# The first quarter's SiLU behind S2 in place of behind A12, and the even groups' conditioning turns behind S1

**Trace summary.** One profiled execution on the slowest core, in us unless ns is written; L12 is line 12 of the kernel. 1 busy time (PEld: TensorE's weight loads), 2 busy tenths in 40 slices (PEclk: granted clock), 3 DMA queues, 4 the chain that ended last, 5 costly groups with the idle time before them and its releaser, 6 DMA issues.

```text
span 1288.2 us, 16432 instructions; the slowest of 8 cores (1273.6 to 1288.2 us)
## 1 busy us (share of the span) xinstructions
PE 1191.0 (92%) x6053; PEld 989.8 (77%) x6053; DVE 863.0 (67%) x1137; ACT 512.3 (40%) x781; POOL 369.3 (29%) x266
## 2 busy tenths in 40 slices
PE   5799999999999999999999999999999889988986
PEld 3287887788887878787787888888888877866765
DVE  4577766667666557564656557758796557888775
ACT  7363212223132213212223533433565346667664
POOL 0114341524424253332416146346250100000000
PEclk9999999999999999898989999999999999998998
DMA  9712443434344454554538976656653523488994
GB/s 281 234 41 64 131 137 86 144 102 131 106 108 139 124 164 116 163 152 139 152 116 262 293 220 208 200 174 192 196 169 89 174 82 112 131 282 279 285 318 144
DMA packets 132900, 213.91 MB, mean 166 GB/s; under 512 B 9812, under 2 KB 60372, under 8 KB 132820
## 3 DMA queue, kind: packets, MB, share of 16 engines
q1 hardware_dynamic: 132624, 212.78, 54.7%
q10 hardware_dynamic: 164, 0.06, 0.0%
q0 software_dynamic: 32, 0.02, 0.0%
HBM read 187.04 MB, written 25.78 MB: 165 GB/s over the span
## 4 chain that ended last, share of the span: by engine, by line
PE 67%; DVE 11%; DMA 9%; ACT 4%; issue 4%; POOL 3%; SPq 1%; DVEq 0%; ACTq 0%; POOLq 0%
PE ps L725 21%; PE ps L727 20%; PE ps L726 20%; DMA g_scr<-a 4%; DMA strip<-in_w_ffn_out_dram 2%; DVE slo L1927 2%; PE ps L856 2%; DVE late_acc L1801 1%; DMA ada<-in_w_ada_dram 1%; POOL a L2155 1%; PE ps L1078 1%; ACT w_high L1226 1%; POOL raw L2155 1%; DVE w_low L1601 1%; ACT shi L1425 1%
## 5 line engine op out<-in xcount | busy, mean ns | idle before, releaser
L1601 DVE TENSOR_TENSOR w_low<-raw,w_high 128x512 fp32r<-128x512 f32 x172 | 136.6, 797 | 147.1 <-ACT w_high L1226 139.2
L1226 ACT ACTIVATE w_high<-raw 128x512 fp32r<-128x512 f32 x172 | 106.5, 630 | 309.2 <-PE ps L727 188.1
L1927 DVE TENSOR_TENSOR slo<-strip,shi 128x1024 fp32r<-128x1024 f32 x118 | 145.7, 1263 | 30.0 <-ACT shi L1425 29.6
L725 PE MATMUL ps<-W2H,gH 128*128 128x512 f32 x385 | 150.6, 391 | 2.3 <-DVE gL L1630 1.6
L727 PE MATMUL ps<-W2H,gL 128*128 128x512 f32 x385 | 149.9, 389 | 0.0
L726 PE MATMUL ps<-W2L,gH 128*128 128x512 f32 x385 | 149.9, 389 | 0.0
L1425 ACT ACTIVATE shi<-strip 128x1024 fp32r<-128x1024 f32 x118 | 122.6, 1057 | 48.9 <-PE ps L727 27.8
L2161 POOL TENSOR_TENSOR raw<-raw 128x512 f32<-128x512 f32 x21 | 37.3, 1775 | 362.1 <-DVE w_low L1601 362.1
L725 PE MATMUL ps<-Ch,w_high 128*128 128x256 f32 x352 | 99.5, 283 | 0.6 <-DVE w_low L1601 0.6
L727 PE MATMUL ps<-Ch,w_low 128*128 128x256 f32 x352 | 99.4, 282 | 0.0
L726 PE MATMUL ps<-Cl,w_high 128*128 128x256 f32 x352 | 99.3, 282 | 0.0
(11 more groups left out here) (345 smaller groups left out, 2949.6 us busy)
## 6 DMA issues: line engine op xcount, KB each, us to landing
late_w<-in_w_ada_dram SPq DMA_DIRECT2D x112, 256.0 KB, 3.3
graw<-g_scr SPq DMA_DIRECT2D x77, 320.0 KB, 3.4
raw<-in_w_ffn_in_dram SPq DMA_DIRECT2D x22, 1024.0 KB, 8.4
strip<-in_w_ffn_in_dram SPq DMA_DIRECT2D x44, 512.0 KB, 12.3
g_scr<-a SPq DMA_DIRECT2D x77, 256.0 KB, 3.7
w2raw<-in_w_ffn_out_dram SPq DMA_DIRECT2D x66, 256.0 KB, 3.8
strip<-in_w_in_dram SPq DMA_DIRECT2D x32, 512.0 KB, 4.7
strip<-in_w_ffn_out_dram SPq DMA_DIRECT2D x22, 512.0 KB, 13.0
```

The source lines that it names most:

```text
L725: pe.matmul(out, lh, rh, start=start, stop=False, skip_group_check=shared)
L1226: act.activation(w_high[j % SLOTS][:, :, :], block_of(op, g), ACT.Copy).then_inc(w_hi, 1)
L1601: dve.tensor_tensor(w_low[j % SLOTS][:, :, :], block_of(*OPS[j]), w_high[j % SLOTS][:, :, :].bitcast(F32), ALU.subtract).then_inc(w_lo, 1)
L1927: dve.tensor_tensor(slo[split_of(p)[0]][:, :], strip[raw_of(p)[0]][:, :], shi[split_of(p)[0]][:, :].bitcast(F32), ALU.subtract).then_inc(s ...
```

**Timings so far.**

- time, median of 3 runs: 1304.38 us (1294.78 to 1385.47)
- the profiled execution, its own time: 1289.98 us
- its span (slowest core): 1288.2 us
- TensorE busy: 1191.0 us, 92% of the span
- VectorE busy: 863.0 us, 67%
- ScalarE busy: 512.3 us, 40%
- GpSimd busy: 369.3 us, 29%
- TensorE granted clock, cores: 0.967 to 0.976 of full
- TensorE busy from 200 to 600 us: 96.88, 97.31, 94.41 and 94.14 us of each 100 us
- TensorE granted clock in the same stretches: 0.98, 1.00, 0.97, 0.93

**Computes.**

```python
mod_lat = (silu(c) @ w_ada + b_ada).reshape(b, 9, D_MODEL)          # D_MODEL = 1024
mod_ctx = (silu(c_ctx) @ w_ada + b_ada).reshape(1, 9, D_MODEL)

def swiglu(h, w_in, w_out):
    hu = h @ w_in
    a, u = hu[..., :D_FF], hu[..., D_FF:]                           # D_FF = 2816
    return (silu(a) * u) @ w_out

x   = x   + 0.5 * gate1 * swiglu(adaln_norm(x,   g_ffn1, mod_lat, 0), w_in, w_out)
ctx = ctx + 0.5 * gate1 * swiglu(adaln_norm(ctx, g_ffn1, mod_ctx, 0), w_in, w_out)
# then: gated mixers (windowed attention, Fourier mixing), a second FFN, a final RMSNorm
```

**Modification.** Three conditions change. ScalarE issues the SiLU of a11 for even groups at the list position of S2 in place of A12, except for group 0, and still waits for the same product (A12) and the same store. TensorE issues the turns of even groups behind S1 in place of S2, and VectorE adds their bias at S3 in place of S1.

```diff
@@ TensorE, the loop over OPS @@
                 mm.then_inc(w_used, 1)
-                if op == "S2" and g in TURN_AT:
+                if g in TURN_AT and op == ("S2" if g % 2 else "S1"):
                     late_turn(TURN_AT[g], g)
@@ ScalarE, first_product(j) @@
-                if op == "A12" and not second:
-                    act.wait_ge(w_used, j + 1)
+                if (op, g) == ("A12", 0) or op == "S2" and not second and i > 0:
+                    act.wait_ge(w_used, OP["A12", g] + 1)
                     if i > 0:
                         act.wait_ge(st11, 16 * i)
                     act.activation(a11[:, :], ps[:, q, :], ACT.Silu).then_inc(silu11, 1)
@@ VectorE, the loop over OPS @@
-                if op == "S1" and g in TURN_AT:
+                if g in TURN_AT and op == ("S1" if g % 2 else "S3"):
                     late_bias(TURN_AT[g], g % 2)
```

**Outcome.** Change in run time: -3.8%.

The changed kernel takes 1252.63 us (median of 4 runs, 1249.38 to 1349.59) against 1303.97 us before (median of 4, 1294.78 to 1385.47); the ratio is 0.962 with a 95% interval of 0.955 to 0.969, so about 49 us or 3.8% less. The highest value of each side is far above its others and is left out of the ratio; in the changed kernel's, the slowest core had a granted clock of 0.847.

The account below looks back on a forecast made before the run. TensorE was taken to bound phase 1, up to about 690 us. Idle time of 12.2 and 11.7 us plus clock of about 12 and 6 us made 42 us; 38 us kept, from 1300 us, gave 1262 us, range 1245 to 1286 us.

Parts of the forecast that it names:

- ScalarE's order carries the loss to TensorE: Behind A12 of even groups: ScalarE stands until a11's store lands, 9.80 us in one case, so w_high and VectorE's items come late.
- The store would land in time for S2: ScalarE waiting only behind S2: the store, landed by 524.77 us, is in time for an S2 ending near 525.4 us.
- Idle time of TensorE, 12.2 us at the turns and 11.7 us at S3: Phase 1: 4 waits of turns for late_acc, 12.2 us, and 6 of S3 for u2, 11.7 us, would go.
- The clock, put at 12 us for the turns and 6 us for S3: Matmul work lost to lower clock beside idle stretches, up to 3.4 or 1.8 us each; about 12 and 6 us regained.
- The sum, 42 us: Phase 1: idle time of 12.2 and 11.7 us plus clock of about 12 and 6 us, before the cut to 38 us.
- The four terms: Phase 1 gains: 12.2 us turn idle, 11.7 us S3 idle, about 12 us clock at turns, 6 us clock at S3 waits.
- The step that was mis-sized: Cut of the 42 us to 38 us for a wait returning at another product; from 1300 us that gives 1262 us.
- The turns: Even groups' turns: the move gives one more product of slack, about 2.8 us.
- The way to the other side: a11's stores move later; S1's turn and banks wait for the SiLU, 2 us more per group pair; about 1322 us.

**Why the prediction was right.**

Forecast were 1262 us (1245 to 1286) and faster; measured were 1252.63 us. The time lies in the range, and the mechanism is the one described; the size was put too low.

The names in short: A12, A22, S2, S1, S3 are the half-size products of a group of weight columns, in TensorE's order; w_high is the high part of the weights that ScalarE prepares for products to come; u2 is a sum of VectorE that S3 waits for; late_acc is the conditioning product that VectorE accumulates beside this, and a turn is the eight small matmuls of TensorE that read it.

The main cause of the gain is one wait on ScalarE. In every pair of groups but the first ScalarE, which takes its instructions in a fixed order, stood behind A12 of the even group until the last store of a11 had landed: 102.6 us in 10 waits between 100 and 650 us, 15.9 us after the change. About 68 of the 102.6 us are the store's own; the first 3.5 us or so of each wait went by for the product A12 itself, and stay (34.9 us) when the wait for the store is removed. With a second buffer for a11, which removes this wait and moves nothing, the next phase began 33.2 us earlier, of the 38.6 us that the whole change brings. The other 5.4 us come with the turns moved behind S1.

- **ScalarE's order carries the loss to TensorE.** The prediction said that ScalarE's stand keeps w_high from VectorE, and with it both the last late_acc item and u2. Right: with the SiLU moved alone the S3 waits vanish and the turn waits fall from 12.2 to 2.9 us. It read the 9.80 us of its row as a wait for the store; some 3.5 us of it were for the product. The Trainium skill, "TensorE: Matmul & The Clock Gate", section "Architectural detail: the array is 16× 32×32, not 1× 128×128", says that ScalarE and VectorE are strict first-in first-out. The trace before agrees: in the 6.3 us in which ScalarE waited for the store alone, no w_high left it, though the next one in its list needs no product later than A12, whose last matmul had started at 518.04 us; it started 0.50 us behind the SiLU.
- **The store would land in time for S2.** The prediction read this from the trace before, as 524.77 us against an S2 ending near 525.4 us. In the changed kernel it is nearly even: the SiLU starts at 503.22 us, 0.1 us after S2's last matmul starts, and ScalarE still waits 15.9 us for the store in all, 4.0 us at most. TensorE feels none of it.
- **Idle time of TensorE, 12.2 us at the turns and 11.7 us at S3.** Both went whole: from 140 to 640 us TensorE is busy for 499.3 us or more on every core.
- **The clock, put at 12 us for the turns and 6 us for S3.** Before, on the profiled core, the granted clock fell to 0.50, the lower of its two levels (1.2 of 2.4 GHz), after each of the four turn waits and after the S3 waits of 2.2, 2.5 and 3.1 us, but not after those of 1.2 to 1.5 us. The length of the wait does not settle it: with the SiLU moved alone a turn wait of 1.0 us was followed by the half clock on core 2, and one of 1.2 us was not on core 3. By stretches of 1 us around the turn wait of 3.19 us in the kernel before (busy time of PE, PEld, DVE, ACT and POOL, granted clock, DMA share, GB/s):

```profile
525.00:526.00 1.00, 0.41 (x2) 0.00 (x0) 0.07 (x1) 1.00 (x3) 0.00 (x0) 1.00 0.00 0
...
527.00:528.00 1.00, 0.00 (x0) 0.00 (x0) 1.00 (x3) 0.42 (x1) 0.00 (x0) 0.89 0.00 0
528.00:529.00 1.00, 0.40 (x2) 0.41 (x3) 1.00 (x2) 0.00 (x0) 0.00 (x0) 0.50 0.51 70
...
533.00:534.00 1.00, 1.00 (x4) 0.78 (x3) 0.00 (x0) 0.00 (x0) 0.00 (x0) 0.50 1.09 141
534.00:535.00 1.00, 1.00 (x5) 0.82 (x4) 0.00 (x0) 0.00 (x0) 0.00 (x0) 0.70 0.61 159
```

  Here the clock (third number from the end) falls within the idle time and stays down for some 6 us of matmuls behind it. After the turn wait of 3.11 us and the S3 wait of 3.12 us it fell only 1.6 and 0.9 us into the matmuls and stayed down for some 3.4 us, so waits of like length cost 1.8 or 3.4 us. Summed over the 20 us stretches of the profiled core, the shortfall is 12.0 us at the turns (1.8 and three times 3.4) and 5.2 us at the three S3 waits; after the change it is 0. The Trainium skill, same page, section "HAM oscillation — how this bites in real kernels", states that idle gaps between matmuls bring the half-rate clock, and that the cost is paid in the matmuls that come next. The trace before agrees: matmuls start 0.43 us apart there in place of 0.23 us.
- **The sum, 42 us.** The four terms make 42 us, and 41.1 us as measured. They were read on core 7, where the next phase begins 39.9 us earlier after the change (644.8 against 684.7 us); the clock falls in part within the idle time, so the sum is slightly high. On the mean of the cores it is 38.6 us, as most cores lost less by the clock.
- **The step that was mis-sized** is the last one: "I keep 38 us, since some wait will come back at another product", taken from 1300 us. No wait came back. That 38 us comes so near the 38.5 us of the profiled pair is luck: the 4 us were taken off for a wait that did not appear. The timed difference is about 49 us, some 10 us more. The profiled execution before, at 1289.98 us, was quicker than all four timed ones (1294.78 us and up). In it the beginning of the next phase spread over 12.6 us from core to core, and over 1.5 us after the change; the spread goes with the clock, whose shortfall from 140 to 640 us is 8 us on the earliest core and 15 us on the latest, for nearly the same idle time (20.7 and 22.2 us). In seven later executions of the kernel before, the clock of every core is on record. One has 0.971 or more on all cores and took 1289.31 us, as the profiled one; in each of the other six, of 1293.15 to 1306.82 us, two or four cores had 0.941 to 0.955 against 0.965 or more on the rest, and in five of them one of these was the slowest. So in those the further time is that of cores with a lower clock; they have no trace here, so what lowered it, and whether the change affects it, stays open.
- **The turns.** Their move gives what the prediction ascribed to it, slack: in the changed kernel no turn waits, and without the move they wait 1.7 to 3.3 us on each core and phase 1 ends 5.4 us later. Moved alone, with the hold-up in place, they bring 25 us, as the turns then wait 4.2 us at most on a core, while the waits of S3 stay (10.6 to 12.0 us on the four cores at full clock). The two parts overlap (the SiLU moved alone brings 42 us, the turns alone 25 us, both about 49 us) because they remove or dodge the same wait.
- **The way to the other side**, for about 1322 us, in which S1's turn and the banks wait for a SiLU made late by a later store, did not come about: no wait of TensorE for the SiLU is in the trace after.

**What to carry to other kernels.**

On an engine that takes a fixed list, the price of a wait is not its length but what stands behind it in the list: an instruction that must wait for a buffer's store belongs behind the work that others need sooner, or gets a second buffer. Ask at which list position the awaited event has already happened; here two products later were enough to take 102.6 us of waiting down to 15.9 us, and with the turns one product later the critical engine went from 23.9 us of idle at two places to none. A wait for two things is booked to the later one: subtract what the other would have cost alone, here some 35 us. Where small idle times of the critical engine are followed by a lower granted clock, count the clock too: on the core profiled here it added 17.2 us to 23.9 us.

**What the runs showed of the hardware.**

A third level of the granted clock turned up, 0.81, and held while TensorE was busy without a break. Busy time by stretch of the kernel with only the turns moved (PE, PEld, DVE, ACT, POOL, granted clock, DMA share, GB/s), core 1 and then core 3 of the same execution:

```profile
140.00:205.00 65.00, 61.98 (x327) 52.49 (x327) 43.80 (x63) 16.68 (x29) 23.75 (x19) 1.00 0.42 137
205.00:370.00 165.00, 165.00 (x788) 144.25 (x787) 97.02 (x134) 37.46 (x63) 59.29 (x47) 0.81 0.35 105
```

```profile
205.00:370.00 165.00, 158.21 (x830) 134.88 (x829) 104.73 (x143) 40.04 (x69) 60.70 (x48) 0.98 0.38 118
```

On core 1 TensorE is busy for all 165 us at 0.81. The level begins near 206 us; the last idle time before it, 1.73 us, had ended at 200.87 us, and the clock was 1.00 between. Its matmuls start 0.26 us apart in place of 0.23 us:

```profile
207.98 0.43 PE L727 MATMUL ps<-B11H,w_low 128*128 128x512 f32 x1
208.24 0.43 PE L725 MATMUL ps<-B22H,w_high 128*128 128x512 f32 x1
```

By this spacing such a stretch costs about 19 us in 165 us (0.03 of 0.26), an estimate; the clock's shortfall, 31 us (0.19 of 165 us), overstates it. It also hides waits that the kernel has at full clock: cores 0, 1, 4 and 5 have such a stretch in this execution, and their S3 waits are halved. They begin the next phase at 675.6 us on the mean, the other four at 664.1 us, 11.5 us sooner. In the changed kernel's profile it is in the tail: cores 0, 1, 4 and 5 have 0.81 from 1150 us on, where cores 2, 3 and 7 have 1.00 up to 1200 us. The four with it end at 1243.1 to 1250.9 us, the four without at 1234.7 to 1246.5 us, 3.7 us sooner on the mean. Whether the stretch itself makes all of these differences was not tested.

The Trainium skill, "TensorE: Matmul & The Clock Gate", section "Seeing it yourself", names a third state of 13/16 of full clock, a limiter that takes a whole die once three of its cores run dense matmuls. The level agrees, 0.81; that it takes the whole die does not: cores 0 and 1 had it while cores 2 and 3 of the same die were at 0.99 and 0.98, and most stretches of eight busy cores are at 1.00.
